# A chunked delta rule: the block inverses' way back through HBM, the copies in another order, and the two Gram products as one

## What was changed

- The inverted blocks and their transposes no longer go from SBUF to SBUF in sixteen DMAs of 16 KB. Each of the two goes in one DMA to a scratch tensor in HBM, and when both have arrived each is read back in one DMA, the transposes first.
- VectorE, no longer GpSimd, takes the transposed blocks (`transposed_bases`: one subtraction from the identity, two masked spreads into `inverseT`), between two convolutions. GpSimd keeps the blocks that aren't transposed. Each of the two has its own semaphore.
- TensorE's first join (`mid_x`) waits for the two spreads of VectorE.
- VectorE's convolutions and the steps of the chain stand in another order: more convolutions ahead of `mid_level`, `last_level` and the first `decayed`; the second tile's `decayed` stands ahead of three half convolutions and not behind them, and the norm of the coming group's second half stands later.
- On ScalarE the second tile's `take_new`, and `z1`, stand ahead of `silu` of the next group's q, k and v and no longer behind it; `after_silu` follows `silu` at once.
- The products k·k and k·q of a head are one matmul of 256 moving columns, and two heads share a bank. The eight banks are now one PSUM tensor.

```diff
@@ -173,6 +173,7 @@
     d_mid = [b[:, 0:P].rearrange("p (h c) -> p h c", h=H) for b in bM]
     d_last = [b[:, P:P + H * 64].rearrange("p (h c) -> p h c", h=H) for b in bM]
     B0, B1, B2, B3, B4 = [v4(b) for b in banks[3:8]]
+    grams = env["bank_row"][:, 4 * 512:6 * 512].rearrange("p (h two n) -> p h two n", h=H, two=2)
 
     sem = env["sem"]
 
@@ -224,13 +225,15 @@
     o_rs = Signal(sem("p1_o_rstd"))
     vec_in, difs, facs, a_mat, qk_d, reduced = parts(sem("p1_vec_differences_factors_a_qk_base"), 2, 3, 4, 2, 1, 1)
     vb_in = Signal(sem("p1_v_scaled"))
-    inv = Signal(sem("p1_inverse"), 10)
+    inv = Signal(sem("p1_inverse"), 13)
     base_in = Signal(sem("p1_base_blocks_in"), 2 * H * 16)
     sol_steps = Signal(sem("p1_base_steps"), 2 * (BASE - 2) + 1)
-    rows_in = Signal(sem("p1_base_inverse_in"), 4 * H * 16)
+    base_out = Signal(sem("p1_base_inverse_out"), 32)
+    rows_in = Signal(sem("p1_base_inverse_in"), 16)
+    rowsT_in = Signal(sem("p1_base_inverseT_in"), 16)
     masked = Signal(sem("p1_base_masked"))
-    whole = Signal(sem("p1_base_whole"), 2)
-    expanded = Signal(sem("p1_base_expanded"), 4)
+    whole = Signal(sem("p1_base_whole"))
+    expanded = Signal(sem("p1_base_expanded"), 2)
     rhs = Signal(sem("p1_rhs"), 2)
     o_q = Signal(sem("p1_o_state"))
     vd_in = Signal(sem("p1_vnew_decayed"))
@@ -242,7 +245,7 @@
     du_mask = Signal(sem("p1_upper_masked"))
 
     ahead = dict(
-        sync=[x_in, y_out, base_in, rows_in],
+        sync=[x_in, y_out, base_in, base_out, rows_in, rowsT_in],
         tensor=[bank_full, scal_full, gcrow_full, gram_full, tok_full, x_full, d_full, ks_full, vhat_full,
                 o2_full, ds_full],
         scalar=[bank_taken, x_sq, x_ln, x_rs, gate_e, silu_done, z_exp, squares, r_ln, ktok_in, x_copied,
@@ -325,6 +328,11 @@
     def tok(g, j=0, n=G_TOK):
         return bass.ds(g * G_TOK + j * P, n)
 
+    def spread(eng, dst, rows, j):
+        blk = const(C_BLK).rearrange("p (b c) -> p b c", c=BASE).unsqueeze(1).to_broadcast([P, H, N_BASE, BASE])
+        return eng.tensor_tensor(dst[:, :, :].rearrange("p h (b c) -> p h b c", c=BASE),
+                                 rows[:, j, :].rearrange("p (h c) -> p h c", c=BASE).unsqueeze(2).to_broadcast([P, H, N_BASE, BASE]),
+                                 blk, ALU.mult)
 
     def sp(eng):
         eng.dma_start(nm_bc[:, :], env["norm_mix"].partition_broadcast(P)).then_inc(params_in, 16)
@@ -365,13 +373,14 @@
                         at = (j * H + h) * N_BASE
                         eng.dma_start(sol[at:at + N_BASE, :, :].rearrange("b r c -> b (r c)"),
                                       rows_A[:, j, h * BASE:(h + 1) * BASE]).then_inc(base_in.sem, 16)
-                for rows, blocks, k in ((rows_N, sol, sol_steps.per - 1), (rows_NT, solT, sol_steps.per)):
-                    sol_steps.after(eng, it.g, k)
-                    for j in range(2):
-                        for h in range(H):
-                            at = (j * H + h) * N_BASE
-                            eng.dma_start(rows[:, j, h * BASE:(h + 1) * BASE], blocks[at:at + N_BASE, :, :]
-                                          .rearrange("b r c -> b (r c)")).then_inc(rows_in.sem, 16)
+                for n, blocks in enumerate((sol, solT)):
+                    sol_steps.after(eng, it.g, sol_steps.per - 1 + n)
+                    eng.dma_start(env["base_bounce"][n].rearrange("q (b r) c -> (q b) (r c)", b=N_BASE),
+                                  blocks[:, :, :].rearrange("b r c -> b (r c)")).then_inc(base_out.sem, 16)
+                base_out.after(eng, it.g)
+                for n, rows, landed in ((1, rows_NT, rowsT_in), (0, rows_N, rows_in)):
+                    eng.dma_start(rows[:, :, :].rearrange("p j (h c) -> p (j h) c", c=BASE),
+                                  env["base_bounce"][n].rearrange("q p c -> p q c")).then_inc(landed.sem, 16)
             if not it.fill:
                 for k in range(KD):
                     eng.dma_start(env["w_o"][:, k, :], env["w_out"][k * P:(k + 1) * P, :]).then_inc(env["w_o_in"], 16)
@@ -489,14 +498,12 @@
                 state.after(eng, T - 1)
             else:
                 a_mat.after(eng, T - 1, 1)
-            for h in range(H):
-                eng.matmul(B1[:, h, :], kT[h], kT[h], start=True, stop=True)
             if j == 1:
                 qk_d.after(eng, T - 1)
             else:
                 ktok_in.after(eng, T - 1)
             for h in range(H):
-                ins = eng.matmul(B2[:, h, :], kT[h], qT[h], start=True, stop=True)
+                ins = eng.matmul(grams[:, h, :, :], kT[h], QKV[it.p][:, h:h + H + 1:H, j * P:(j + 1) * P], start=True, stop=True)
             ins.then_inc(gram_full.sem, 1)
 
         def settle():
@@ -568,7 +575,7 @@
             difs.after(eng, T1, 1)
             a_mat.after(eng, T1)
             qk_d.after(eng, T1)
-            expanded.after(eng, g, 2)
+            inv.after(eng, g, 3)
             settle()
             for j in range(2):
                 mid_x(j)
@@ -582,7 +589,7 @@
                 mid_d(j)
             fill(2)
             for j in range(2):
-                inv.after(eng, g, 4 * j + 4)
+                inv.after(eng, g, 4 * j + 7)
                 settle()
                 last_x(j)
             fill(2)
@@ -594,7 +601,7 @@
 
         def solved(it, j):
             T = it.g * 2 + j
-            inv.after(eng, it.g, 9 + j)
+            inv.after(eng, it.g, 12 + j)
             rhs.after(eng, T)
             for h in range(H):
                 ins = eng.matmul(B3[:, h, :], M[j][:, h, :], R[:, h, :], start=True, stop=True)
@@ -831,14 +838,13 @@
                 take_keys(it, 1)
                 take(it, "z0")
                 output_norm(it, 0)
+                take_new(it, 1)
+                take(it, "z1")
                 if it.fill:
                     silu(it)
-                take_new(it, 1)
-                if it.fill:
                     after_silu(it)
                 else:
                     take_glu(it, 3)
-                take(it, "z1")
                 output_norm(it, 1)
                 take_y(it, 0)
                 return
@@ -946,11 +952,11 @@
 
             d_exp.after(eng, T, 1)
             gram_full.after(eng, T)
-            eng.tensor_tensor(A[j][:, :, :], B1, Dl[:, :, :], ALU.mult).then_inc(a_mat.sem, 1)
+            eng.tensor_tensor(A[j][:, :, :], grams[:, :, 1, :], Dl[:, :, :], ALU.mult).then_inc(a_mat.sem, 1)
             a_mat.after(eng, T, 1)
             eng.tensor_tensor(A[j][:, :, :], A[j][:, :, :], bcast(f, P), ALU.mult).then_inc(a_mat.sem, 1)
             du_mask.after(eng, T)
-            eng.tensor_tensor(QKd[j][:, :, :], B2, Du[:, :, :], ALU.mult).then_inc(qk_d.sem, 1)
+            eng.tensor_tensor(QKd[j][:, :, :], grams[:, :, 0, :], Du[:, :, :], ALU.mult).then_inc(qk_d.sem, 1)
             masked.after(eng, T)
             eng.tensor_reduce(rows_A[:, j, :].rearrange("p (h c) -> p h c", c=BASE),
                               A_base[:, :, :].rearrange("p h (b c) -> p h c b", c=BASE), AX.X, ALU.add).then_inc(reduced.sem, 1)
@@ -997,12 +1003,22 @@
             state.after(eng, T - 1)
             eng.tensor_tensor(S[:, :, :], S[:, :, :], bcast(egl, P), ALU.mult).then_inc(st_dec.sem, 1)
 
+        def transposed_bases(it):
+            rowsT_in.after(eng, it.g)
+            r = rows_NT[:, :, :].rearrange("p j (h c) -> p (j h) c", c=BASE)
+            eng.tensor_tensor(r, mid(id_base[:, :], 2 * H), r, ALU.subtract).then_inc(inv.sem, 1)
+            vhat_full.after(eng, it.g * 2 - 1)
+            inv.after(eng, it.g, 1)
+            for j in range(2):
+                spread(eng, M[j], rows_NT, j).then_inc(inv.sem, 1)
+
         def mid_level(it, j):
             for n, s in enumerate(MID):
                 up, dn = slice(s, s + 32), slice(s + 32, s + 64)
                 d_full.after(eng, it.g, j + 1)
                 if j == 0 and n == 0:
                     expanded.after(eng, it.g)
+                    inv.after(eng, it.g, 3)
                 eng.tensor_scalar(M[j][up, :, dn], d_mid[j][up, :, :], -1.0, None, ALU.mult).then_inc(inv.sem, 1)
                 eng.tensor_scalar(T_[j][dn, :, up], d_mid[j][dn, :, :], -1.0, None, ALU.mult).then_inc(inv.sem, 1)
 
@@ -1098,21 +1114,23 @@
                 convolve(it, 1, 0)
                 if not it.fill:
                     conv_ops(12)
+                transposed_bases(it)
+                convolve(it, 1, 1)
+                if not it.fill:
+                    glu_part(it, 1)
                 for j in range(2):
                     mid_level(it, j)
-                convolve(it, 1, 1)
                 convolve(it, 2, 0)
+                convolve(it, 2, 1)
                 if not it.fill:
-                    glu_part(it, 1)
                     conv_ops(6)
                 for j in range(2):
                     last_level(it, j)
-                convolve(it, 2, 1)
                 convolve(it, 3, 0)
+                convolve(it, 3, 1)
```

(27 more changed lines are left out.)

## The computation

```python
qkv = jax.nn.silu(causal_dwconv(qkv, conv_w))
...
a_mat = jnp.where(strict, bc[..., :, None] * jnp.einsum('bhncd,bhnsd->bhncs', kc, kc) * decay, 0.0)
rhs = jnp.concatenate([bc[..., None] * vc, (bc * jnp.exp(gc))[..., None] * kc], axis=-1)
sol = lax.linalg.triangular_solve(a_mat + jnp.eye(CHUNK, dtype=a_mat.dtype), rhs,
                                  left_side=True, lower=True, unit_diagonal=True)
u_c, w_c = sol[..., :dv], sol[..., dv:]
qk = jnp.einsum('bhncd,bhnsd->bhncs', qc, kc) * decay
...
def step(S, inp):
    q_i, k_i, u_i, w_i, qk_i, gl_i = inp
    v_new = u_i - jnp.einsum('bhcd,bhde->bhce', w_i, S)
    o_i = jnp.einsum('bhcd,bhde->bhce', q_i, S) + jnp.einsum('bhcs,bhse->bhce', qk_i, v_new)
    S = S * gl_i[..., None, None] + jnp.einsum('bhcd,bhce->bhde', k_i, v_new)
    return S, o_i
```

## The kernel as it stood

| what | before |
|---|---|
| median of 3 timed runs | 2537.31 us (2534.9 to 2538.5) |
| the profiled execution | 2534.38 us, its span 2532.5 us |
| PE busy, mean granted clock | 2234.2 us (88%), 0.929 |
| VectorE (DVE) busy | 1449.9 us (57%) |
| ScalarE (ACT) busy | 693.4 us (27%) |
| GpSimd (POOL) busy | 407.3 us (16%) |
| GpSimd's first step on the inverses (L1176), starts in the eight groups | 135.96, 247.43, 358.90, 472.87, 584.37, 696.22, 806.16, 918.23 us |
| from 459 to 473 us: 2112 packets by DMA, busy share of the 16 DMA engines | 0.16 |
| from 498 to 512 us: PE busy, granted clock | 14.00 of 14.00 us, 1.00 |
| from 512 to 520 us: PE busy | 0.74 of 8.00 us |

### Its profile

The page is one execution under the profiler, slowest core; times in us unless marked ns, Lnnn a source line. Parts: engine busy times, 40 slices in busy tenths (PEclk is TensorE's granted clock), DMA queues, the critical chain, the costliest instruction groups (busy, mean ns, idle before and its releaser), DMA issues.

```text
span 2532.5 us, 41937 instructions
## 1 busy us (share of the span) xinstructions
PE 2234.2 (88%) x13920; PEld 1560.0 (62%) x13921; DVE 1449.9 (57%) x3751; ACT 693.4 (27%) x1701; POOL 407.3 (16%) x407
## 2 busy tenths in 40 slices
PE   7977888887888855999999884999999999999997
PEld 6867777675867745676677443555555555555554
DVE  2656666675656678999889925333333333333332
ACT  2322313132231312222222120222222223222222
POOL 0001010000011000000000001333333333323332
PEclk9988898888888877999999886999999999999999
DMA  5001000000100221121121126593767773799543
GB/s 183 20 4 32 27 6 28 5 28 5 32 12 21 94 71 37 52 80 69 66 75 59 58 91 266 187 415 132 307 245 280 306 280 120 311 408 369 217 182 126
DMA packets 119768, 336.04 MB, mean 133 GB/s; under 512 B 41640, under 2 KB 56104, under 8 KB 103280
## 3 DMA queue, kind: packets, MB, share of 16 engines
q1 hardware_dynamic: 94384, 275.95, 28.7%
q0 software_dynamic: 25280, 58.79, 6.7%
HBM read 291.66 MB, written 63.96 MB: 140 GB/s over the span
## 4 chain that ended last, share of the span: by engine, by line
PE 67%; DVE 14%; issue 10%; DMA 3%; SPq 2%; ACT 2%; POOL 1%; DVEq 0%; POOLq 0%; ACTq 0%
PE bank L2023 22%; PE bank L2035 10%; PE bank L1388 7%; PE bank L423 6%; PE bank L1353 5%; DVE conv_out L1544 4%; PE bank L2010 2%; DVE base_blocks L972 2%; DVE base_update L969 2%; PE bank L2031 2%; SPq L373 1%; DMA expert_w<-in_w_up 1%; PE bank L436 1%; PE bank L1418 1%; PE bank L1346 1%
## 5 line engine op out<-in xcount | busy, mean ns | idle before, releaser
L2023 PE MATMUL bank<-expert_w,gathered_T 128*64 128x256 f32 x4992 | 574.0, 383 | 11.5 <-issue 5.5
L2023 PEld LDWEIGHTS bank<-expert_w,gathered_T 128*64 128x64 f32 x4992 | 354.2, 137 | 230.1 <-issue 61.5
L423 PE MATMUL bank<-hT,mixer_weights 128*128 128x256 f32 x1536 | 354.7, 391 | 0.0
L423 PEld LDWEIGHTS bank<-hT,mixer_weights 128*128 128x128 f32 x1536 | 298.3, 196 | 42.9
L2035 PE MATMUL bank<-expert_w,hidden_T 128*64 128x512 f32 x1248 | 298.2, 598 | 0.0
L2148 DVE COPY gate_rows<-bank 128x128 f32<-128x128 f32 x156 | 45.5, 292 | 312.6 <-ACT sigmoid_gate L2085 312.6
L1353 PE MATMUL bank<-hT,mixer_weights 128*128 128x256 f32 x896 | 196.5, 380 | 0.7 <-ACT hT L1441 0.7
L1544 DVE SCALAR_TENSOR_TENSOR conv_out<-glu,dw_taps,conv_out 128x256 f32<-128x256 f32 x480 | 192.6, 479 | 0.0
L1353 PEld LDWEIGHTS bank<-hT,mixer_weights 128*128 128x128 f32 x896 | 171.1, 191 | 24.6 <-ACT hT L1441 1.1
L1544 DVE SCALAR_TENSOR_TENSOR conv_out<-qkv,dw_taps,conv_out 128x256 f32<-128x256 f32 x420 | 168.9, 479 | 0.0
L2229 POOL DMA_INDIRECT out<-normed_sums,entries_store x78 | 79.3, 1017 | 550.7 <-DVE normed_sums L2143 541.2
(11 more groups left out here) (308 smaller groups left out, 3257.5 us busy)
## 6 DMA issues: line engine op xcount, KB each, us to landing
expert_w<-in_w_gate SPq DMA_DIRECT2D x64, 1024.0 KB
expert_w<-in_w_up SPq DMA_DIRECT2D x64, 1024.0 KB
expert_w<-in_w_down SPq DMA_DIRECT2D x64, 1024.0 KB
x_group<-in_x SPq DMA_DIRECT2D x16, 1024.0 KB, 5.7
residual<-in_x SPq DMA_DIRECT2D x8, 1024.0 KB, 9.0
x_rows<-x_mixed SPq DMA_DIRECT2D x8, 1024.0 KB, 5.1
h_rows<-h_ffn SPq DMA_DIRECT2D x8, 1024.0 KB, 6.9
mixer_weights<-in_w_in SPq DMA_DIRECT2D x3, 2048.0 KB, 17.5
```

Of the source, the lines that this page charges most:

```text
L423: ins = eng.matmul(dst[:, (q // 2) * G_TOK:(q // 2 + 1) * G_TOK], w_sb[:, k, c * P:(c + 1) * P], hT[:, k, :], start=(k == 0), stop=(k == K ...
L2023: ins = eng.matmul(bGU[part][q * TOK:(q + 1) * TOK, 0:2 * COLS], xT[:, c, j * TOK:(j + 1) * TOK], wgu[half][:, :, k, at:at + COLS], start= ...
```

## Timing with the edit

| | before | after |
|---|---|---|
| median of the timed runs | 2537.9 us (2534.9 to 2538.7) | 2508.6 us (2506.7 to 2512.1) |
| span of the profiled execution | 2532.5 us | 2506.4 us |
| PE busy, mean granted clock | 2234.2 us, 0.929 | 2231.4 us, 0.934 |
| DVE busy | 1449.9 us | 1481.8 us |

A forecast was written before the change was run, and what follows sets the result against it. No engine was taken as full; two waits set each group's length: the inverted blocks' way back and the group's end. 44 + 31, about 75 us, less a few for new waits, gave 2466 us, range 2446 to 2492.

The forecast's parts named there:

- the way back of the inverted blocks: Inverted blocks' return to TensorE's first join: join near 471.3, not 476.85; 5.5 us in each of eight groups, 44 us.
- the group's end: End of each group: v_new copied before SiLU, output norm's square earlier; 4.5 us more in seven groups, 31 us.
- VectorE ends its convolutions at 469.2: VectorE before the first join: convolutions end at 469.2, then about 2 us for subtraction and two spreads.
- the late output norm: ScalarE at a group's end: its square comes near 516 instead of 526.23, 5.5 us of that from the earlier join.
- SiLU stays bound by the convolutions: ScalarE at a group's end: SiLU still waits for the last convolution although v_new is copied ahead; no size given.
- Gram products: Joined k·k and k·q products on TensorE: save under 0.4 us a tile, 2 us at most.
- The strongest way to a slower kernel: HBM reads of some 8 us each delay both inverses, 2 us lost per group: 2553 us; chance of slower 0.04.

## Afterwards

### Why the prediction was right in sign and wrong in size

The forecast was 2466 us, range 2446 to 2492; measured were 2508.6 us, against 2537.9 before. The kernel is 4.1 us faster in each of seven steps from group to group, and about 10 were forecast (5.5 from the way back of the inverted blocks, 4.5 from the group's end). Of the sum's two terms, 44 us for the way back came out as 26 (3.5 us in each of seven groups, 1.8 in the eighth), and 31 us for the group's end as 5.

**The main cause of the measured gain** is the shorter way back of the inverted blocks. From the last step of the block inverse to TensorE's first join it took 17.0 us before and 13.6 after, 3.5 us a group of the 4.1. The stretch has two parts. The steps on the transposed blocks begin 11.4 us after the last step of the inverse in place of 13.0, and from their start to the join it is 2.2 us in place of 4.0: VectorE makes one subtraction and two spreads in 1.7 us, where GpSimd made two subtractions and two spreads in 3.8 us. So by the traces the quicker DMAs gave 1.6 us of it, as the blocks lay waiting for most of what they saved, and the other engine with its shorter list 1.9 us. No run here changes one of the two alone. With the reordering alone taken back the kernel took 2515.0 us and kept 23 of its 29 us.

**The way back: right mechanism, term too large.** The prediction said: the transposed blocks are there by 468 to 469 on the clock of the old trace, VectorE ends its convolutions at 469.2, two us of work, join 5.5 us earlier. The DMAs were faster than that: two out and one back took 1.9 to 2.7 us each, the blocks were there 5.7 us after the last step of the inverse (465.6 on the old clock), and they lay ready 6 us before VectorE came. The step that failed is "VectorE ends its convolutions at 469.2": in the fourth group they ended 11.8 us after the last step of the inverse and not 9.4. The prediction took the convolutions' old duration while the change put GpSimd's three steps beside them. Six convolution steps took 4.94 us for 2.46, single ones 1.48 us for 0.48. With GpSimd held back until VectorE was through, they took 2.46 us again and the kernel 2490.4 us: 2.3 us at each join were lost to that collision. Without it the way back took 11.2 us in place of 17.0, 5.8 us less, which is about the 5.5 of the forecast. The eighth group missed for another reason as well: VectorE has a longer piece of another convolution ahead of the blocks there. The Trainium skill, page "SBUF — State Buffer", section "Who interferes with whom", says that a VectorE instruction with two inputs in SBUF contends with a GpSimd instruction that reads SBUF, and that the port pair they share is an exclusive lock. The trace agrees: a convolution step, which has two inputs in SBUF, began at 458.03 beside a spread of GpSimd that ran from 457.91 to 459.23, ended at 459.51 and so took 1.48 us for 0.48. How much the place in VectorE's program weighs was shown by putting the transposed blocks ahead of the convolutions: 2460.2 us.

**The group's end: the wrong wait.** The prediction took ScalarE's copy of v_new behind SiLU, with TensorE idle for 7.68 us, and the late output norm as what sets the end: 4.5 us in each of seven groups. Both did come earlier (the square for the output norm 46.0 us behind the first join and not 49.4), but the next group began only 0.7 us earlier by that. It waits for the squares of its own q and k, which follow SiLU, which follows the last convolution, and that chain was untouched: from the second tile's solve to the squares 12.0 us before and 12.1 after. The copy of v_new left the way between SiLU and squares (0.5 us less), and the second tile's decay, moved ahead of the last convolutions, came in (0.6 us more). The output norm did hold the next group, by less than forecast: before, it kept ScalarE from the norms of the next q and k for 1.9 to 2.0 us in four of seven groups and for next to nothing in three, 1.1 us in the mean and 0.1 after. The prediction itself wrote that SiLU stays bound by the convolutions; the step that failed is that it counted the whole advance of the output norm as the group's gain, where the next group waits first for the squares. With the last convolutions moved forward the way from the second tile's solve to the squares was 9.1 us for 12.1, and the kernel took 2489.6 us, though the second tile's decay came 4.6 us later and its state 2.3 us later by that. The output norm's square came 0.8 us earlier there, so this run alone doesn't clear the norm; a group became 2.4 us shorter, three times that.

**A gain that was given back in part.** At the end two waits went. TensorE has finished the second tile before the squares come, so that their sums begin 0.3 us after them and not 1.9 (in the fourth group before, squares ready at 522.65, sums begun at 524.42), and ScalarE is free when the sums are there (1.1 us less). But TensorE now comes to the sums out of 8.2 us of idle time, at a granted clock of 0.50, and the sixteen instructions take 3.57 us. Before, they took 1.84 us in four groups and 3.41 to 3.57 in three, 2.5 us in the mean (why in these three isn't shown); with the few products behind them that is 1.3 us more. So of 2.7 us the stretch from squares to norms kept 1.5, and the one behind it grew by 0.7. With products that nobody reads in the idle time, clock 1.00, the kernel took 2488.6 us, 3.1 us a group less. The prediction had no term for it.

**Gram products.** One matmul for k·k and k·q was priced at 2 us at most, and that held: with the two products apart again the kernel took 2509.3 us, the same within the interval.

**The strongest way to a slower kernel,** reads from HBM of some 8 us each, didn't occur: 2.7 and 2.9 us.

One thing is left open. The start of the pass up to the first group's norms differs by up to 5 us between traces of these kernels (80.0 to 85.3 us), without an order that follows the edits; the sums here rest on the steps between groups for that reason.

### What to carry to other kernels

When a wait is taken away, follow the next group's first inputs back, each by itself: the engine that idles longest (here TensorE, for v_new) may not be what the next round waits for. When work is moved from one of VectorE and GpSimd to the other to run side by side, price both at what they take together, or set them one behind the other; and put the step that others wait for ahead of the work that fills time, not behind it. Idle time of TensorE in front of a short, critical group of products can cost twice: the wait, and here 3.57 us in place of 1.84 behind it. And read such a stretch in every round of the loop: before the change the same sixteen instructions took 1.84 us in four rounds and about 3.5 in three, and what ended the wait for the norms was different in the two cases.

### What the hardware showed that I had not expected

- A convolution step of VectorE on 128x256 float32, 0.48 us alone, took up to 1.48 us beside a masked spread of GpSimd, and a multiplication by a column, 0.34 us alone, took 1.36 us. Three steps of GpSimd (3.7 to 3.9 us in all) cost VectorE about 2.5 us in each of the three orders tried (4.94 for 2.46 us, 4.17 for 1.67, and 2.63 for 0.61 with 1.81 for 1.29). GpSimd itself lost little: its subtraction took 1.06 us in place of 0.72, its two spreads 2.73 in place of 2.48.
- Products of one column aren't free of the clock: sixteen instructions on 128x1 took 3.57 us at a granted clock of 0.50 and 1.84 to 1.92 us at the higher one.
- 128 KB written to HBM from 32 partitions and read back over 128 partitions in pieces of 128 bytes took 1.9 to 2.0 us out and 2.7 to 2.9 us back, each in one DMA. Issuing the same bytes in eight DMAs took 5.3 us for the issues alone.
